# Projecting and routing in one block: the output projection woven into the start of the expert layer

## The diff under test

Both blocks become one, `project_and_peer`. The projection goes tile by tile, both halves of a tile together, through two PSUM banks instead of four, and tile 0's norm, transpose and four score products stand between its units, as do `topk(0)` to `topk(2)` and the first half of head 0's dot products on VectorE. The ring of `v` now lies where `w_out` lies, so the first gather of `v` waits for the last projection unit. For the tiles after the first, statistics move from step 0 to 2, the norm from step 1 to 3, the transpose from step 2 to 3, and the scores from steps 3 and 4 to 4 and 5. In layer 0 the load of the first half of `w_out` stays at the start of the block, and that half is now used first. `keep_outputs` of layer 1 writes its result in a tile-major layout.

```diff
-def peer_phase(nc, m, l, out):
-
-
-    s = m.sems
+def project_and_peer(nc, m, l, out):
+
+
+    s, so = m.sems, m.osems
+    sw = (s.ow0, s.ow1)
+    rows = m.rows
     u_flat, v_flat = m.p_u.rearrange("l e d -> (l e) d"), m.p_v.rearrange("l e d -> (l e) d")
     x, ps = m.x, m.ps
     STEPS = TILES * PH
...
+            if rows:
+                load_out(m, sp, m.w_out, 0)
+            router_weights(m, sp, l)
+            sp.wait_ge(so.ev.h, so.ev.at(2 * TILES))
...
+                        if h == 0 and j == 0:
+                            pool.wait_ge(so.mm.h, so.mm.at(2 * TILES))
...
+            def projected(t):
+                for b in range(2):
+                    n = 2 * t + b
+                    dve.wait_ge(so.mm.h, so.mm.at(n + 1))
+                    if n >= 1:
+                        dve.wait_ge(s.xup.h, s.xup.at(n))
+                    nc.vector.tensor_tensor(m.oproj[:, :], ps[6 + b][:, :], m.gate[:, cond_of(t), b * 512:(b + 1) * 512], ALU.mult).then_inc(so.ev.h, 1)
+                    dve.wait_ge(so.ev.h, so.ev.at(n + 1))
+                    xv = x[:, t, b * 512:(b + 1) * 512]
+                    q = nc.vector.tensor_tensor(xv, xv, m.oproj[:, :], ALU.add)
+                    q.then_inc(s.xup.h, 1)
...
+                    if g == 0 and j == RING:
+                        projected(3)
...
+            projected(0)
             normed(0)
+            projected(1)
             topk(0)
+            projected(2)
             topk(1)
             for g in range(STEPS):
                 t, i = divmod(g, PH)
                 if i == 0:
                     ch(nc.vector.tensor_copy(m.h2p[:, :], m.ph[:, :]))
-                if i == 1 and t + 1 < TILES:
+                if i == 3 and t + 1 < TILES:
                     normed(t + 1)
                 if i == 2 and t >= 1:
                     added(t - 1)
                 if g + 2 < STEPS:
                     topk(g + 2)
+                if g == 1:
+                    projected(4)
                 head(g)
...
             def statistics(t):
-                ch(nc.scalar.activation(m.junkA[:, :], x[:, t, :], ACT.Square, accum_out=m.ss[:, t:t + 1]))
+                act.wait_ge(s.xup.h, s.xup.at(2 if t == 0 else 2 * TILES))
+                ch(nc.scalar.activation(m.junkA[:, :] if t else m.phT[:, :, :].rearrange("p c t -> p (c t)"), x[:, t, :], ACT.Square, accum_out=m.ss[:, t:t + 1]))
                 ch(nc.scalar.activation(m.ss[:, t:t + 1], m.ss[:, t:t + 1], ACT.Ln, scale=1.0 / D, bias=m.eps[:, 0:1]))
                 nc.scalar.activation(m.rs[:, t:t + 1], m.ss[:, t:t + 1], ACT.Exp, scale=-0.5).then_inc(s.prs.h, 1)
 
             def turned(t):
                 act.wait_ge(s.ptp.h, s.ptp.at(t + 1))
                 for b in range(2):
-                    q = nc.scalar.activation(m.phT[:, 4 * b:4 * b + 4, :], ps[6 + b][:, :].rearrange("p (c t) -> p c t", c=4), ACT.Copy)
+                    q = nc.scalar.activation(m.phT[:, 4 * b:4 * b + 4, :], ps[(2 if t == 0 else 6) + b][:, :].rearrange("p (c t) -> p c t", c=4), ACT.Copy)
                 q.then_inc(s.pht.h, 1)
 
             def scored(t, n):
                 act.wait_ge(s.pqp.h, s.pqp.at(4 * t + n + 1))
                 nc.scalar.activation(m.S[:, t % 2, n * 512:(n + 1) * 512], ps[n if t == 0 else 6 + n % 2][:, :], ACT.Copy).then_inc(s.pse.h, 1)
 
...
             statistics(0)
             turned(0)
-            for n in range(4):
-                scored(0, n)
+            scored(0, 0)
+            scored(0, 1)
             for g in range(STEPS):
                 t, i = divmod(g, PH)
                 more = t + 1 < TILES
-                if i == 0 and more:
+                if i == 2 and more:
                     statistics(t + 1)
+                if g == 1:
+                    scored(0, 2)
+                    scored(0, 3)
                 act.wait_ge(s.smx.h, s.smx.at(2 * g + 1))
                 nc.scalar.activation(m.sm[:, :], m.sm[:, :], ACT.Exp).then_inc(s.sme.h, 1)
                 act.wait_ge(s.smx.h, s.smx.at(2 * g + 2))
                 nc.scalar.activation(m.gx[:, :], m.gx[:, :], ACT.Exp, scale=-2.0 * GELU_C).then_inc(s.sme.h, 1)
-                if i == 2 and more:
+                if i == 3 and more:
                     turned(t + 1)
-                if i in (3, 4) and more:
-                    scored(t + 1, 2 * i - 6)
-                    scored(t + 1, 2 * i - 5)
+                if i in (4, 5) and more:
+                    scored(t + 1, 2 * i - 8)
+                    scored(t + 1, 2 * i - 7)
...
+            def project(t, b):
+                if t == 0:
+                    pe.wait_ge(sw[b].h, sw[b].at(16))
+                else:
+                    pe.wait_ge(so.ev.h, so.ev.at(2 * t + b - 1))
+                for k in range(KC):
+                    q = nc.tensor.matmul(ps[6 + b][:, :], m.mixT[:, t, k, :], m.ew[:, b, k, :], start=(k == 0), stop=(k == KC - 1))
+                q.then_inc(so.mm.h, 1)
+
             def turn(t):
                 pe.wait_ge(s.phr.h, s.phr.at(t + 1))
+                if t == 1:
+                    pe.wait_ge(so.ev.h, so.ev.at(2 * TILES))
                 for k in range(KC):
-                    q = nc.tensor.transpose(ps[6 + k // 4][:, (k % 4) * P:(k % 4 + 1) * P], m.ph[:, k * P:(k + 1) * P], m.ident[:, :])
+                    q = nc.tensor.transpose(ps[(2 if t == 0 else 6) + k // 4][:, (k % 4) * P:(k % 4 + 1) * P], m.ph[:, k * P:(k + 1) * P], m.ident[:, :])
                 q.then_inc(s.ptp.h, 1)
...
+            project(0, 0)
+            project(0, 1)
+            project(1, 0)
             turn(0)
-            for n in range(4):
-                score(0, n)
+            project(1, 1)
+            score(0, 0)
+            project(2, 0)
+            project(2, 1)
+            score(0, 1)
+            for t in (3, 4):
+                project(t, 0)
+                project(t, 1)
+            score(0, 2)
+            score(0, 3)
             for g in range(STEPS):
                 t, i = divmod(g, PH)
                 more = t + 1 < TILES
-                if i == 2 and more:
+                if i == 3 and more:
                     turn(t + 1)
-                if i in (3, 4) and more:
-                    score(t + 1, 2 * i - 6)
-                    score(t + 1, 2 * i - 5)
-                if i == 0 and t == 0:
-                    pe.wait_ge(s.pse.h, s.pse.at(4))
+                if i in (4, 5) and more:
+                    score(t + 1, 2 * i - 8)
+                    score(t + 1, 2 * i - 7)
+                if i == 0 and t < 2:
+                    pe.wait_ge(s.pse.h, s.pse.at(2 * t + 2))
                 if i == 0 and t >= 2:
...
-def out_project(nc, m, l, w_out, rows, missing):
-
-
-    s = m.osems
-    sw = (m.sems.ow0, m.sems.ow1)
-    units = [(b, t) for b in (1, 0) for t in range(TILES)]
...
-            for b in missing:
-                load_out(m, sp, w_out, b)
-            router_weights(m, sp, l)
...
-            for n, (b, t) in enumerate(units):
-                if t == 0:
-                    pe.wait_ge(sw[b].h, sw[b].at(16))
-                if n >= 4:
-                    pe.wait_ge(s.ev.h, s.ev.at(n - 3))
-                for k in range(KC):
-                    q = nc.tensor.matmul(m.ps[4 + n % 4][:, :], m.mixT[:, k, t * P:(t + 1) * P], m.ew[:, b, k, :], start=(k == 0), stop=(k == KC - 1))
-                q.then_inc(s.mm.h, 1)
...
-        m.ph = r.take(D)
+        m.junk = r.take(D)
         m.wqA = r.take(12, D)
         m.phT = r.take(KC, P)
         m.bcp = r.take(2, D)
-        m.ur = Arena(20480).take(RING, D)
+        m.vr = Arena(20480).take(RING, D)
         m.wqB = Arena(28672).take(4, D)
-        m.vr = Arena(32768).take(RING, D)
...
+        m.ph = Arena(43264).take(D)
+        m.oproj = Arena(44288).take(512)
...
-            peer_phase(nc, m, l, out if l == DEPTH - 1 else None)
+            project_and_peer(nc, m, l, out if l == DEPTH - 1 else None)
```

More of the change, by code:

```diff
@@ L250, in _ @@
             for t in range(TILES):
-                ch(nc.scalar.activation(m.junk[:, :], x[:, t, :], ACT.Square, accum_out=m.ss[:, t:t + 1]))
+                ch(nc.scalar.activation(m.ph[:, :], x[:, t, :], ACT.Square, accum_out=m.ss[:, t:t + 1]))
                 ch(nc.scalar.activation(m.ss[:, t:t + 1], m.ss[:, t:t + 1], ACT.Ln, scale=1.0 / D, bias=m.eps[:, 0:1]))
@@ L460, in scored @@
                 nc.scalar.activation(m.S[:, t % 2, n * 512:(n + 1) * 512], ps[n if t == 0 else 6 + n % 2][:, :], ACT.Copy).then_inc(s.pse.h, 1)
+            if rows:
+                for t in range(TILES):
+                    act.wait_ge(so.tp.h, so.tp.at(t + 1))
+                    for b in range(2):
+                        q = nc.scalar.activation(m.mixT[:, t, 4 * b:4 * b + 4, :], ps[b][:, :].rearrange("p (c t) -> p c t", c=4), ACT.Copy)
+                    q.then_inc(so.tpe.h, 1)
             statistics(0)
             turned(0)
-            for n in range(4):
-                scored(0, n)
+            scored(0, 0)
+            scored(0, 1)
```

(69 more changed lines are left out.)

## What the kernel has to compute

```python
        x = x + g1 * out                      # out = mix @ w_out
        h = rms_norm(x, P['norm_ffn'][l]) * (1 + sc2) + sh2
        x = x + g2 * peer(h, P, l)
...
    q = (x @ P['p_w_q'][l]).reshape(m, PEER_HEADS, 2, PEER_DKEY)
    s = jnp.einsum('mhpd,hpnd->mhpn', q, P['p_sub_keys'][l]).astype(F32)
    top_s, top_i = lax.top_k(s, PEER_TOPK)
...
    best_s, best_pos = lax.top_k(cand_s, PEER_TOPK)
...
        act = jax.nn.gelu(jnp.einsum('pd,phkd->phk', xb, u[eb]).astype(F32)) * gb
        return jnp.einsum('phk,phkd->pd', act.astype(xb.dtype), v[eb])
```

## Where the time went without the edit

| | before |
|---|---|
| median of 3 runs | 5031.48 us (5030.91 to 5032.65) |
| the profiled execution | 5030.14 us, its span 5028.3 us |
| granted TensorE clock, mean | 0.956 |
| busy: PE, DVE, POOL, ACT | 78%, 62%, 53%, 21% |
| DMA | 1508.47 MB, mean 300 GB/s |
| L529, TensorE, weighted sum | 5120 records, 2446.5 us busy; idle before it 712.9 us, of that 586.1 us until a `v` gather landed |
| L407, VectorE, dot product | 1280 records, mean 1218 ns; idle before it 847.7 us, of that 847.5 us until a `u` gather landed |
| L338 and L344, GpSimd, gathers of `u` and `v` | 1280 each, mean 949 and 951 ns |
| L1173, TensorE, output projection | 320 records, mean 609 ns |
| L505, TensorE, scores | 640 records, mean 600 ns |

### Profiler output for the unedited kernel

The page is one execution under the profiler, slowest core; times in us unless marked ns, Lnnn a source line. Parts: engine busy times, 40 slices in busy tenths (PEclk is TensorE's granted clock), DMA queues, the critical chain, the costliest instruction groups (busy, mean ns, idle before and its releaser), DMA issues. The chain is left out here.

```text
span 5028.3 us, 41364 instructions
## 1 busy us (share of the span) xinstructions
PE 3944.6 (78%) x11732; PEld 1822.6 (36%) x11732; DVE 3105.2 (62%) x8304; ACT 1054.5 (21%) x2804; POOL 2675.1 (53%) x2872
## 2 busy tenths in 40 slices
PE   6596696887977878877788898668878778788777
PEld 2354562332322323222256666423323223233222
DVE  0114737777777677776335656367777776777774
ACT  1202221111111111111244544111111111111111
POOL 1100004777777777777532222037776776777775
PEclk8897798999999999999999999889999999999999
DMA  9910026999999999999911011159999999999998
GB/s 391 368 43 10 24 92 256 399 403 406 391 409 405 393 405 395 402 406 409 335 45 47 24 47 37 75 222 398 401 408 390 409 405 388 407 392 399 409 408 347
DMA packets 456215, 1508.47 MB, mean 300 GB/s; under 512 B 50838, under 2 KB 99894, under 8 KB 455228
## 3 DMA queue, kind: packets, MB, share of 16 engines
q0 software_dynamic: 371104, 1347.37, 67.9%
q1 hardware_dynamic: 80284, 141.82, 7.9%
q10 hardware_dynamic: 4608, 16.78, 0.8%
HBM read 1484.84 MB, written 20.94 MB: 299 GB/s over the span
## 5 line engine op out<-in xcount | busy, mean ns | idle before, releaser
L529 PE MATMUL psall<-work 128*128 128x512 f32 x5120 | 2446.5, 609 | 712.9 <-DMA work<-in_p_v,idx 586.1
L407 DVE CUSTOM_DVE_ANT_0 work<-work,psall 128x1024 f32<-128x1024 f32 x1280 | 1517.5, 1218 | 847.7 <-DMA work<-in_p_u,idx 847.5
L338 POOL DMA_INDIRECT work<-in_p_u,idx x1280 | 1215.2, 949 | 1041.9 <-DVE idx L389 569.3
L529 PEld LDWEIGHTS psall<-work 128*128 128x128 f32 x5120 | 891.0, 190 | 2263.6 <-issue 1172.5
L344 POOL DMA_INDIRECT work<-in_p_v,idx x1280 | 1217.8, 951 | 475.6 <-issue 333.8
L484 ACT ACTIVATE work<-ident,work 128x128 f32<-128x128 f32 x1280 | 487.4, 399 | 1899.7 <-PE psall L529 1866.9
L1361 PE MATMUL psall<-work 128*128 128x512 f32 x640 | 283.5, 596 | 9.2 <-ACT work L1453 5.4
L505 PE MATMUL psall<-work 128*128 128x512 f32 x640 | 282.1, 600 | 2.5 <-ACT work L455 2.5
L1334 POOL TENSOR_SCALAR work<-work 128x256 f32<-128x256 f32 x40 | 33.8, 846 | 379.6 <-ACT work L1445 379.6
L505 PEld LDWEIGHTS psall<-work 128*128 128x128 f32 x640 | 123.1, 193 | 158.0 <-issue 158.0
L1556 DVE TENSOR_TENSOR work<-psall,work 128x128 f32<-128x128 f32 x560 | 116.5, 282 | 98.5 <-ACT work L1472 98.5
(11 more groups left out here) (272 smaller groups left out, 3721.2 us busy)
## 6 DMA issues: line engine op xcount, KB each, us to landing
work<-in_w_ada SPq DMA_DIRECT2D x64, 768.0 KB, 12.2
work<-in_p_u,idx POOLq DMA_INDIRECT x1280, 8.1
work<-in_p_v,idx POOLq DMA_INDIRECT x1280, 8.2
work<-in_o_w_in SPq DMA_DIRECT2D x40, 512.0 KB, 7.0
work<-in_p_w_qT SPq DMA_DIRECT2D x32, 512.0 KB, 13.5
wqk_rows<-work ACTq DMA_DIRECT2D x32, 512.0 KB, 7.3
work<-wqk_rows SPq DMA_DIRECT2D x2, 6144.0 KB, 20.7
work<-mod_rows SPq DMA_DIRECT2D x16, 512.0 KB, 5.4
```

The source lines that it names most:

```text
L338: nc.gpsimd.indirect_dma_start(m.ur[:, b, :], None, u_flat, bass.IndirectOffsetOnAxis(ap=e, axis=0)).then_inc(s.ud[b].h, 16)
L407: nc.vector.tensor_tensor_reduce(m.ur[:, b, :], m.ur[:, b, :], m.h2p[:, :], 1.0, 0.0, ALU.mult, ALU.add, m.d16[:, j:j + 1]).then_inc(s.ufr ...
L529: q = nc.tensor.matmul(o[:, k * 512:(k + 1) * 512], m.dgb[:, j % DIAGS, :], m.vr[:, b, k * 512:(k + 1) * 512], start=(i == 0 and j == 0), ...
```

## Timing with the edit

New time over old: 0.9894, so faster.

The changed kernel takes 4976.9 us (median; 4975.9 to 4986.8) against 5032.1 us for the kernel before, which has one run more here than in the table of before: a ratio of 0.9894, interval 0.9882 to 0.9907, or 55.2 us less. The forecast was 4962.

The account below looks back on a forecast made before the run. Full DMA engines set the pace of each layer's 40 steps, so the first gather of v decides. Savings of 34 (layer 0), 31 (layer 1) and 4 us (stall) sum to 69, giving 4962 us, range 4946 to 4982.

Parts of the forecast that it names:

- What holds the stretch to its length: Once gathers of u and v alternate, full DMA engines (share 1.03, 409 GB/s) set the pace of a layer's 40 steps.
- The path in layer 0: Projection start to first gather of v in layer 0: 99 instead of 132.6 us, a gain of 34 us.
- The path in layer 1: Layer 1: gain of 34 us less 3 us for the norm's vectors queued behind the router weights, leaving 31 us.
- The stall of the full ring of `u`: Start of each layer's gathers: VectorE is further ahead, so the stall goes, 2 us a layer, 4 in all.
- The sum: Whole kernel: 34 + 31 + 4 = 69 us saved.
- one way to a slower kernel: Later norm and scores starve the search or hold up the weighted sum, 10 us at eight tile changes: 5042 us; slower 0.02.
- the barrier: Between the two blocks before the change, on the path to the first gather of v; no size given.

Follow-up runs that it names:

- later tiles' slots back: The changed kernel with statistics, norm, transpose and scores of tiles 2 to 4 back in their old steps, tile 1's left later; 4982.1 us, ratio 0.9896.

## Looking back

### Why the prediction held, and why its sum was 14 us too high

**The cause of the gain.** From the first gather of `v` to its end an expert layer takes nearly the same time in both kernels: 1668.5 and 1681.2 us in the two layers before, 1676.8 and 1681.2 after. So the kernel ends earlier by as much as that stretch begins earlier, less a few microseconds. The change moved its beginning, the first gather of `v`, from 132.6 to 99.6 us after the start of the projection in layer 0 and from 133.6 to 108.6 in layer 1, 33.0 + 25.0 = 58.0 us in all, and the time fell by 55.2 us. Four edits of the changed kernel follow the same line (each saving is against the kernel before as timed beside it, 5032.1 us for the change, 5034.3 for the edits):

| kernel | first `v` gather, layers 0 and 1 | earlier than before, sum | saved against before |
|---|---|---|---|
| tile 0's work behind the projection | 131.5, 130.4 | 4.3 us | 8.1 us |
| the change | 99.6, 108.6 | 58.0 us | 55.2 us |
| later tiles' slots back | 99.5, 108.6 | 58.1 us | 52.2 us |
| norm's vectors loaded first | 99.6, 98.8 | 67.8 us | 66.4 us |
| tile 3 emptied before the dot products | 88.9, 97.8 | 79.5 us | 74.2 us |

**What holds the stretch to its length: not shown.** I had taken the DMA engines as full (share 1.03, 409 GB/s) and as what sets the pace. A second limit lies close by. GpSimd issues a gather in 0.94 us and, where it waits for nothing, starts the next 0.30 us later, one each 1.24 us. At 128 rows of 4 KB that is about 422 GB/s. In the window that I had read for the DMA engines, 880 to 920 us of the kernel before, GpSimd is busy for 30.25 us with 33 gathers, and with 0.30 us between them that fills all 40. The time from issue to landing says that the transfers fell slowly behind: in the kernel before, gathers of `v` issued between 850 and 860 us landed after 6.4 us and those issued between 950 and 960 after 9.7 (medians), until GpSimd had to wait for a buffer that TensorE still held:

```profile
971.33 0.94 POOL L344 DMA_INDIRECT work<-in_p_v,idx  x1 [4.75 <-PE psall L529]
```

So the two rates are 3% apart, with the DMA engines the slower, and over the 1652 us from the first to the last gather of `v` in layer 0 the 1263 gathers would fill about 1570 at GpSimd's cadence; the rest is mostly its waits for buffers. No run changed either rate alone, and which of them a faster stretch would have to raise first stays open. The gain of this change doesn't depend on it, as the change touches neither.

**The path in layer 0: right.** I counted three projection units, norm, transpose, a fourth unit, a score product, three searches and eight dot products, then VectorE's late eviction and the last two units, and came to 99 us for the first gather of `v`; it came at 99.6. `u` was put at 50 and came at 48.7. That the late eviction holds the start back was shown by moving it in front of the dot products: TensorE's wait fell from 10.9 to 1.7 us, `v` started 10.7 us earlier in layer 0, and the kernel took 4960.0 us.

**The path in layer 1: a term too small.** I took off 3 us for the norm's scale and shift, which are issued behind 8 MB of router weights at the start of the block. They cost 9.0 us: VectorE stood until they landed, 25.3 us after their issue, and the gain of the layer was 25.0 us and not 31. Before the change the whole projection hid this load. The 3 us were not worked out from the row that they named. Its 163 GB/s is a mean over 3190 to 3230 us of the kernel before, where the load is issued only from 3213.4 on. The trace of the kernel before had the figure: the two vector loads of layer 1 landed 23.5 and 25.5 us after their issue. In the changed kernel the rest of what tile 0's norm needs is ready 17.6 us after the start of the projection (3221.69 - 8.96 - 3195.12), so a price of 7 us or more could have been estimated. With the vectors issued ahead of the weights the wait was gone, `v` started at 98.8 us and the kernel took 4967.9 us. The Trainium skill, "DMA: Bandwidth & Descriptors", section "Queues, rings and completion order", says that within a queue each DMA engine consumes descriptors in ring order. The trace agrees: 26.5 us from issue to landing behind the weights, 8.2 us ahead of them (medians).

**The stall of the full ring of `u`: wrong sign.** I added 4 us because the stall near the start would go. It moved and grew. Stalls over 0.5 us on that ring in the first 130 us after the first gather of `v` were 2.6 us before in layer 0 and 3.9 in layer 1 (2.54 + 1.35); after, they were 9.2 (5.37 + 3.79) and 8.6 (4.81 + 3.79). The stretches from the first gather of `v` to the end of both layers grew by 8.2 us in the profiled executions (3349.8 to 3358.0), all of it in layer 0; layer 1's stayed at 1681.2 although its early stalls grew by 4.7, so a stall doesn't simply add to the time. In the four kernels with tile 0's work between the projection units the two stretches together are 3352.6 to 3358.0, in the two with it behind the projection 3343.8 and 3349.8, so a few microseconds may be given back; single executions scatter by about as much, and how much exactly stays open. Why the ring runs full again was not tried. The stall of 3.79 us comes where VectorE does tile 1's norm and a search in a row, 12 us without a dot product (889.38 to 901.36); tile 1's norm stood in its later step in every edited kernel.

**The sum.** Forecast: 34 us for layer 0, 31 for layer 1 and 4 for the stall, 69 in all. Measured: 33.0 + 25.0 of earlier starts in the profiled execution, and 55.2 between the medians. Of the 14 us between 69 and 55.2, 6 are layer 1's vectors, 1 is layer 0 and 4 the stall that didn't go; the last 3 are a remainder with no shown cause. The profiled execution itself, the slowest of the changed kernel, shortened its span by only 43.4 us: of the 58.0, 8.2 went into the longer stretches, 5.4 into the later start of layer 0's projection, and 1.0 into the work between the layers. The other executions were about 10 us shorter and have no profile, so the remainder can't be placed.

**The other ways the time could have gone.** I had named one way to a slower kernel, that the later steps of the next tile's norm and scores hold up the search or the weighted sum. For tiles 2 to 4 they cost nothing measurable, since with their old steps the ratio was 0.9896 against 0.9894; tile 1's were not tried. The fallen barrier and the rest of the merge are worth 8 us (3.5 to 13.6): with tile 0's work put behind the whole projection, but in one block, the kernel took 5026.2 us against 5034.3. I had named the barrier as part of the path and given it no price of its own.

### What to carry to other kernels

- Where a long stage keeps its length whatever stands ahead of it, price a change ahead of it by the moment at which the stage begins, not by the work it overlaps; here about nine tenths or more of each microsecond gained there reached the end. What limits the stage itself is a separate question: look at the engine that issues the transfers too, not only at the share of the DMA engines.
- A start moved earlier finds loads that the old start hid. List for the first consumer everything it waits for, with what stands ahead of it in the same queue, and read from the old trace how long after its issue it lands. Here the small vectors belonged ahead of the large weights.
- When the gate is a unit on another engine, follow what frees its buffers: an eviction of 0.7 us behind 9 us of other work cost 10.7 us of start time in layer 0, and that came back by changing one condition.

### What the runs showed of the hardware that I had not expected

After 10.9 us without work TensorE took 15.99 us for two projection units that take 13.90 elsewhere in the same stretch. The windows of the changed kernel around it (stretch, its us, busy of PE, PEld, DVE, ACT, POOL, clock, DMA share, GB/s):

```profile
754.10:768.00 13.90, 13.88 (x33) 5.88 (x31) 13.01 (x48) 0.60 (x1) 0.00 (x0) 1.00 0.30 120
768.00:778.80 10.80, 0.00 (x0) 0.00 (x0) 10.72 (x21) 0.22 (x1) 6.51 (x7) 0.72 0.56 172
778.80:784.00 5.20, 5.16 (x8) 2.29 (x9) 5.04 (x8) 0.00 (x0) 2.16 (x3) 0.61 1.01 392
784.00:794.70 10.70, 10.70 (x27) 4.72 (x26) 10.18 (x35) 1.49 (x5) 0.00 (x0) 1.00 0.23 77
```

The granted clock is 1.00 before the idle time, 0.72 within it, 0.61 over the first 5.2 us behind it, a mix of the two levels with most of it near 1.2 GHz, and 1.00 again after. That is 2.1 us on the path, a part of the wait's price that its idle time doesn't show: in the kernel with tile 3 emptied early TensorE idled 1.7 us there, the same two units took 14.00 us at a clock of 1.00, and the first gather of `v` moved by 10.7 us although the wait shrank by 9.1 only.

Code that no kernel here changed also moved: the start of layer 0's projection lies between 690.1 and 696.3 us in the six profiled executions, about a tenth of the gain measured.
